# Prompt's sparse attention: three banks for turned probabilities and one for value products

## The chip, the cores and the metric

The kernel runs on one core of a Trainium2 chip (trn2). The metric is the device time of one execution in microseconds (us); lower is better. The median of three runs of the kernel before is 4322.23 us (4320.92 to 4322.81).

## What is computed

One step of a one-layer encoder for a prompt of 2048 frames (first frames of a new stream) and a sample of 8 streams with 16 frames each behind 2048 cached ones. The layer projects its input, runs two groups of eight attention heads, projects their outputs and ends with an MLP. The change concerns group A on the prompt alone:

```python
def dsa_block(q, iq, iw, qpos, k_all, v_all, ik_all, kpos, rel_bias, k_top):
    ...
    score = jnp.einsum('bth,bths->bts', iw.astype(jnp.float32) * (H_IDX ** -0.5), jax.nn.relu(dots))
    ...
    sel_score, sel = lax.top_k(score, k_top)
    ...
    logits = jnp.einsum('btkgd,btnkd->btkgn', qg, k_sel).astype(jnp.float32) * (HEAD_DIM ** -0.5) + bias
    ...
    p = jax.nn.softmax(logits, axis=-1).astype(v_sel.dtype)
    out = jnp.einsum('btkgn,btnkd->btkgd', p, v_sel)
```

An indexer scores every admissible key for every query, the top 256 keys are kept, and softmax attention runs over those. There are 8 query heads and 2 key/value heads.

## The kernel before

The program is a row of phases: input projection, prompt's dense attention (group B), **prompt's sparse attention** (`prompt_sparse_phase`, about 1180 to 2041 us of the profile), the same for the sample, output projection, MLP. Phases on either side of the sparse one are not touched. Each phase ends at a barrier of all engines, so the sparse phase takes as long as its slowest chain of work.

**Groups.** The phase goes through 32 groups (t, m): a tile t = 0 to 15 of 128 queries, and one of the two key/value heads m with its four query heads. Group number x is 2t + m. The keys are not gathered: all t + 1 blocks of 128 keys are scored and a mask takes the unselected ones out. For one group:

- TensorE (PE) multiplies queries and keys into one of four PSUM banks `ps_s` (`score_unit`, L1259 and L1260); VectorE (DVE) adds the mask and the position bias and writes logits to `probs` (L1408); ScalarE (ACT) exponentiates a head's row in place (L1344).
- For each block kb of keys, `turn(x, kb)` (L1268) transposes the probabilities of the four heads on PE, 128x128 each, into one bank `ps_t`; ACT copies that bank to one of four SBUF buffers `pT` (`copy_turned`, L1335).
- `weigh(x, kb)` (L1279) multiplies `pT` by the values into `ps_o`. Even and odd blocks go to the lower and upper 64 partitions of the bank, and all blocks of a group add up there. The profile shows one value product as two matmuls, so a pair of them is a row with x4.
- When the group's last block is in, ACT copies `ps_o` to SBUF (`finish` on ACT, L1351, 128x512), and PE adds the two halves and turns them back into a `ps_s` bank (`finish` on PE, L1289, here called the join; x8 in the profile). DVE scales the result (L1523), POOL stores it.

**PSUM.** There are eight banks: four `ps_s`, two `ps_t` (n % 2, n counting all blocks of all groups) and two `ps_o` (x % 2).

**Order.** All engines walk through one list of ticks that is computed beforehand. A tick holds score units of a group, at most one `turn` of the group before it, and steps of the indexer and of the top-256 selection for later tiles. The selection is a chain that alternates between ACT (L1357, L1363 to L1365) and DVE (L1471 to L1476, L1451 to L1464, L1421 to L1430). `turn` of a block stands in a tick k, its `weigh` in k + 2 at the earliest (LAG = 2); `weigh` is issued for two blocks at a time. If a group's last `turn` stands in tick e, ACT copies its `ps_o` in tick e + 4 and PE joins in tick e + 5 (FLAG = 5). Every engine works strictly in order. **Boundary x** below is the place where the first value products of group x follow the end of group x - 1; the result copy and the join that stand there are those of group x - 1.

**Waits that matter here.** `turn` of block n waits until ACT has copied the block that held its bank (`pT_out` at n - NTB + 1). `weigh` waits for the copy of its own block, and the first `weigh` of a group waits until the `ps_o` bank that it starts over has been copied out (`outT_out`). The join waits for the copy of its own group's `ps_o` (`outT_out` at x + 1).

Of the kernel before, what the change touches and what calls it, by code (L numbers as in the profile page):

```python
# [23 lines left out]
HD = 64  # L24
# [953 lines left out]
def prompt_sparse_phase(nc, mem, ev, d, own, ahead):  # L978

    def sb(name, shape, dt=FP32):  # L980
        return mem.sb(name + "_sp", shape, dt)

    def pb(name):
        return mem.pb(name + "_sp")

    two = range(2)
    GH = HA // KVA
    NQ, NTB, NR, NPT, LAG, FLAG = 4, 2, 10, 4, 2, 5
    ORDER = [(i, a) for a in two for i in range(4)]
    QG, SLOT, BEHIND = own.QG, own.SLOT, 2  # L990
    NEAR = 2 * P - 32
# [2 lines left out]
    keys, v = own.keys, sb("v", [P, NT, KVA * HD])  # L994
# [12 lines left out]
    pT = [sb(f"pT{i}", [P, BANK]) for i in range(NPT)]  # L1007
    outT = [slots[mem.loans.TURNED][:, (2 + i) * BANK:(3 + i) * BANK] for i in two]
# [13 lines left out]
    sign_sum, side, enough, made = sb("sign_sum", [P, 1]), sb("side", [P, 1]), sb("enough", [P, NT]), sb("made", [P, 1])  # L1022
    ps_s = [pb(f"ps_s{i}") for i in range(NQ)]
    ps_t = [pb(f"ps_t{i}") for i in range(NTB)]
    ps_o = [pb(f"ps_o{i}") for i in two]

    def index_chunks(t):
        s = (t + 1) * P
        return [(c, min(BANK, s - c)) for c in range(0, s, BANK)]

    def head_chunks(t):
        s = (t + 1) * P
        if s > BANK and s % BANK == P:
            cut = [*range(0, s - 5 * P, BANK), s - 5 * P, s - 2 * P, s]
        else:
            cut = [*range(0, s, BANK), s]
        return list(zip(cut, [b - a for a, b in zip(cut, cut[1:])]))
# [29 lines left out]
    for x in range(NX + 1):  # L1067
        scores = [("head", x, j, c) for j in range(GH) for c in range(len(head_chunks(groups[x][0])))] if x < NX else []
        turns = [(x - 1, kb) for kb in range(groups[x - 1][0] + 1)] if x else []
        n = max(len(scores), len(turns), 6)  # L1070
# [32 lines left out]
    def group_ended(k):  # L1103
        b = ticks[k]["turn"] if 0 <= k < len(ticks) else None
        return b[0] if b and b[1] == groups[b[0]][0] else None
# [4 lines left out]
    for k, tick in enumerate(ticks):  # L1110
# [11 lines left out]
        x = group_ended(k - FLAG)  # L1122
# [4 lines left out]
    def halves_used(x):  # L1127
        return HD if groups[x][0] == 0 else P
# [9 lines left out]
    @block.sync  # L1138
    def _(sp):
        def load_q(kind, n, t):  # L1140
            if n >= 1 and kind == "index":
                sp.wait_ge(ev("index_scored"), i0[indexed[n - 1] + 1])
            elif n >= 2 and kind == "head":
                sp.wait_ge(ev("head_scored"), a0[2 * (t - 1)])
            own.load_q(sp, kind, n % NBUF[kind], t)

        def load_v(q):
            rows = slice(q * BANK, (q + 1) * BANK)
            sp.dma_start(v[:, 4 * q:4 * q + 4, :], d["p_a_v"][rows, :].rearrange("(t p) e -> p t e", p=P)).then_inc(ev("v_in", q), 16)

        rel = d["rel_t"]
        sp.dma_start(near[:, :, :], bass.AP(tensor=rel.tensor, offset=REL0 - NEAR + P, ap=[[HA * RELW - 1, P], [RELW, HA], [1, NEAR]])).then_inc(ev("near_in"), 16)
        load_q("head", 1, 1)
        for q in range(4):
            load_v(q)
        load_q("index", 1, indexed[1])
        for t in range(2, NT):
            load_q("head", t, t)
            if t + 2 in indexed[2:]:
                load_q("index", indexed.index(t + 2), t + 2)  # L1160
        sp.wait_ge(ev("weighted"), c0_of[NT])
        sp.wait_ge(ahead.ev("cleared"), 1)
        ahead.load_small(sp)
        for pr in (0, 1):
            ahead.load_keys(sp, pr)
        sp.wait_ge(ev("mask_ready"), NT)
        for pr in (2, 3):
            ahead.load_keys(sp, pr)
# [52 lines left out]
    @block.tensor  # L1221
    def _(pe):
        def weigh_heads(a):
            _, t, c = a
            n, w, u = ring[a], index_chunks(t)[c][1], c0_of[t] + c
            if n >= NQ:
                name, value = released[n - NQ]
                pe.wait_ge(ev(name), value)
            pe.wait_ge(ev("weights_built"), indexed.index(t) + 1)
            pe.wait_ge(ev("relu_out"), HI * (u + 1))  # L1230
            for k, (i, half) in enumerate(ORDER):
                slot = slice(i * SLOT, (i + 1) * SLOT)
                mm = pe.matmul(ps_s[n % NQ][slot, 0:w], wsel[t % 2][:, i, half, :], relu[(HI * u + k) % NR][:, 0:w], start=(half == 0), stop=(half == 1))
            mm.then_inc(ev("weighted"), 1)

        def score_unit(a):
            n = ring[a]
            if n >= NQ:
                name, value = released[n - NQ]
                pe.wait_ge(ev(name), value)  # L1240
            if a[0] == "head":
                _, x, j, c = a
                t, m = groups[x]
                c0, w = head_chunks(t)[c]
                b, done = t % 2, "head_scored"
                of = [q[b][:, m * GH + j, :] for q in (q_hi["head"], q_lo["head"])]
                pe.wait_ge(ev("q_in_head", b), 16 * 8 * (t // 2 + 1))
            else:
                _, t, c, k = a
                c0, w = index_chunks(t)[c]  # L1250
                b, m, done = 0, 0, "index_scored"
                i, half = ORDER[k]
                own = slice(i * HI * SLOT + half, (i + 1) * HI * SLOT, 2)
                of = [q[b][:, :, :].rearrange("p h n -> p (h n)")[:, own] for q in (q_hi["index"], q_lo["index"])]
                pe.wait_ge(ev("q_in_index", b), 16 * 16 * (indexed.index(t) + 1))
            for q in range(c0 // BANK, (c0 + w - 1) // BANK + 1):
                pe.wait_ge(ev("k_in", q), 16 * 6)
            k = keys[a[0]][:, m, c0:c0 + w]
            pe.matmul(ps_s[n % NQ][:, 0:w], of[0], k, start=True, stop=False)  # L1259
            pe.matmul(ps_s[n % NQ][:, 0:w], of[1], k, start=False, stop=True).then_inc(ev(done), 1)  # L1260

        def turn(x, kb):
            n = b0[x] + kb
            pe.wait_ge(ev("probs_out"), e0[x + 1])
            if n >= NTB:
                pe.wait_ge(ev("pT_out"), n - NTB + 1)
            for j in range(GH):
                tr = pe.transpose(ps_t[n % NTB][:, j * P:(j + 1) * P], probs[x % 2][:, j, kb * P:(kb + 1) * P], ident[:, :])  # L1268
            tr.then_inc(ev("turned"), 1)

        def weigh(x, kb):
            t, m = groups[x]
            n = b0[x] + kb
            pe.wait_ge(ev("pT_out"), n + 1)
            pe.wait_ge(ev("v_in", kb // 4), 16)
            if kb == 0 and x >= 2:
                pe.wait_ge(ev("outT_out"), x - 1)
            half = slice(kb % 2 * HD, kb % 2 * HD + HD)
            pe.matmul(ps_o[x % 2][half, :], v[:, kb, m * HD:(m + 1) * HD], pT[n % NPT][:, :], start=(kb < 2), stop=(kb >= t - 1)).then_inc(ev("weighed"), 1)  # L1279

        def finish(x):
            pe.wait_ge(ev("outT_out"), x + 1)
            n = ring["final", x]
            name, value = released[n - NQ]
            pe.wait_ge(ev(name), value)
            pe.wait_ge(ev("join_in"), 32)
            r = halves_used(x)
            for j in range(GH):
                mm = pe.matmul(ps_s[n % NQ][:, j * HD:(j + 1) * HD], outT[x % 2][0:r, j * P:(j + 1) * P], join[0:r, :], start=True, stop=True)  # L1289
            mm.then_inc(ev("joined"), 1)  # L1290

        pe.wait_ge(ev("ident_in"), 16)
        waiting = []
        for k, tick in enumerate(ticks):
            for a in tick["qk"]:
                if a[0] == "sum":
                    weigh_heads(a)
                else:
                    score_unit(a)
            if tick["turn"]:  # L1300
                turn(*tick["turn"])
            b = ticks[k - LAG]["turn"] if k >= LAG else None
            if b:
                waiting.append(b)
                if len(waiting) == 2 or b[1] == groups[b[0]][0]:
                    for b in waiting:
                        weigh(*b)
                    waiting = []
            if group_ended(k - FLAG) is not None:
                finish(group_ended(k - FLAG))  # L1310

    @block.scalar
    def _(act):
# [32 lines left out]
        def finish(x):  # L1346
            act.wait_ge(ev("weighed"), b0[x + 1])
            if x >= 2:
                act.wait_ge(ev("joined"), x - 1)
            r = halves_used(x)  # L1350
            act.copy(outT[x % 2][0:r, :], ps_o[x % 2][0:r, :]).then_inc(ev("outT_out"), 1)  # L1351

        def sum_apart(t):
            w = (t + 1) * P
# [1484 lines left out]
```

## Time and profile before

| what | value |
|---|---|
| median of three runs | 4322.23 us |
| the profiled execution | 4319.72 us, of which 4317.9 us from the first to the last instruction |
| busy over the span: PE, DVE, ACT, POOL | 89%, 51%, 43%, 5% |
| sparse phase of the prompt | about 1180 to 2041 us |
| value products (L1279) | 544 matmuls, 167.0 us busy on PE |
| transposes of probabilities (L1268) | 1088 matmuls, 172.4 us busy on PE |
| copies of turned probabilities (L1335) | 272 on ACT, 157.6 us |
| copies of finished results (L1351) | 32 on ACT, 19.1 us |

A row of the timeline gives start and duration in us, the engine, the line, the operation, what is written and read, the shape and a count; in brackets, the engine's idle time before it and the line that ended the idle time. PEld rows are weight loads; they overlap with matmuls. The granted clock of TensorE is given as a share of 2.4 GHz: 1.00 or 0.50.

### The profile page before, as it was taken

To read this page: it belongs to the slowest core of one execution; us is meant where nothing else is said; L and a number is where in the kernel's file an instruction comes from. 1 tells how busy PE (TensorE), PEld (TensorE's weight loads), DVE (VectorE), ACT (ScalarE), POOL (GpSimd) and SP (SyncE) were. 2 spreads that over 40 slices of the span, in tenths; PEclk is the share of its full clock that TensorE was granted. 3 is DMA by queue.
4 is the path that set the end of the run, shared out by engine and by line. 5 is a ranking of instruction groups with operands and counts; after the bars stand their busy time and mean duration, and the time that the engine had idled before them with its cause. 6 is when DMAs were issued, how large, how long until landed. Compare 5 with 4: busy or idle time off the path is not lost. (4 is left out here: it accounts for less than half of the span.)

```text
span 4317.9 us, 58490 instructions
## 1 busy us (share of the span) xinstructions
PE 3861.5 (89%) x21510; PEld 3164.2 (73%) x21510; DVE 2219.4 (51%) x4666; ACT 1846.3 (43%) x3120; POOL 197.1 (5%) x267
## 2 busy tenths in 40 slices
PE   6999998988867888988786788799999999999998
PEld 6899986777644554554354577798988989889886
DVE  5322227777756776775386433352533525345264
ACT  4111115666655766675443422242433424334243
POOL 0000000000011110100100001000000000000000
PEclk9999998999979999999897999899999999999999
DMA  4335444533032211102797646544444444445354
GB/s 136 112 126 159 125 132 106 114 88 88 23 80 55 57 35 33 33 25 50 229 326 230 196 138 209 185 128 155 149 163 132 160 147 147 158 135 166 127 179 142
DMA packets 556546, 558.98 MB, mean 129 GB/s; under 512 B 225921, under 2 KB 457361, under 8 KB 551997
## 3 DMA queue, kind: packets, MB, share of 16 engines
q1 hardware_dynamic: 539666, 500.61, 39.1%
q0 software_dynamic: 16592, 54.55, 4.0%
q8 instruction: 178, 2.92, 0.3%
q14 instruction: 110, 0.90, 0.1%
HBM read 444.70 MB, written 110.36 MB: 129 GB/s over the span
## 5 line engine op out<-in xcount | busy, mean ns | idle before, releaser
L2693 DVE TENSOR_TENSOR w_lo<-w_raw,w_hi 128x2048 fp32r<-128x2048 f32 x191 | 437.9, 2292 | 629.9 <-ACT w_hi L2659 613.5
L2659 ACT CAST w_hi<-w_raw 128x2048 fp32r<-128x2048 f32 x191 | 364.1, 1906 | 550.8 <-PE ps_y L2644 541.6
L2623 PE MATMUL ps_u<-h_hi,w_hi 128*128 128x384 f32 (+1 forms) x1536 | 505.5, 329 | 32.3 <-DVE w_lo L2693 21.2
L2625 PE MATMUL ps_u<-h_hi,w_lo 128*128 128x384 f32 (+1 forms) x1536 | 502.8, 327 | 0.0
L2624 PE MATMUL ps_u<-h_lo,w_hi 128*128 128x384 f32 (+1 forms) x1536 | 502.8, 327 | 0.0
L2642 PE MATMUL ps_y<-w_hi,hid_hi 128*128 128x512 f32 x1088 | 423.5, 389 | 0.5 <-DVE w_lo L2693 0.4
L2644 PE MATMUL ps_y<-w_hi,hid_lo 128*128 128x512 f32 x1088 | 423.4, 389 | 0.0
L2643 PE MATMUL ps_y<-w_lo,hid_hi 128*128 128x512 f32 x1088 | 423.3, 389 | 0.0
L375 PE MATMUL ps_u<-hT_hi,wi_hi 128*128 128x436 f32 (+1 forms) x920 | 337.9, 367 | 16.3 <-DVE hT_lo L504 13.2
L377 PE MATMUL ps_u<-hT_hi,wi_lo 128*128 128x436 f32 (+1 forms) x920 | 333.2, 362 | 0.0
L376 PE MATMUL ps_u<-hT_lo,wi_hi 128*128 128x436 f32 (+1 forms) x920 | 332.5, 361 | 0.0
L2623 PEld LDWEIGHTS ps_u<-h_hi,w_hi 128*128 128x128 f32 x1536 | 292.0, 190 | 38.5 <-DVE w_lo L2693 27.4
L2624 PEld LDWEIGHTS ps_u<-h_lo,w_hi 128*128 128x128 f32 x1536 | 292.0, 190 | 0.2
L2625 PEld LDWEIGHTS ps_u<-h_hi,w_lo 128*128 128x128 f32 x1536 | 291.7, 190 | 0.0
L884 DVE TENSOR_TENSOR p_lo_fo<-ps_t_fo,p_hi_fo 128x512 fp32r<-128x512 f32 (+1 forms) x320 | 192.3, 607 | 95.7 <-ACT p_hi_fo L839 93.2
L2642 PEld LDWEIGHTS ps_y<-w_hi,hid_hi 128*128 128x128 f32 x1088 | 204.2, 188 | 43.4 <-DVE w_lo L2693 1.2
L2644 PEld LDWEIGHTS ps_y<-w_hi,hid_lo 128*128 128x128 f32 x1088 | 204.2, 188 | 42.3
L2643 PEld LDWEIGHTS ps_y<-w_lo,hid_hi 128*128 128x128 f32 x1088 | 204.2, 188 | 42.3
L839 ACT CAST p_hi_fo<-ps_t_fo 128x512 fp32r<-128x512 f32 (+1 forms) x320 | 163.1, 515 | 139.3 <-PE ps_t_fo L795 138.0
L444 ACT ACTIVATE o_hi<-ps_u 128x436 fp32r<-128x436 f32 (+1 forms) x90 | 48.0, 534 | 396.1 <-PE ps_u L377 396.1
L1408 DVE CUSTOM_DVE_ANT_0 probs_sp<-ps_s_sp,mask_sp 128x512 f32<-128x512 f32 (+4 forms) x312 | 160.4, 527 | 109.9 <-PE ps_s_sp L1260 78.2
L1335 ACT COPY pT_sp<-ps_t_sp 128x512 f32<-128x512 f32 x272 | 157.6, 587 | 101.7 <-PE ps_t_sp L1268 101.0
(302 smaller groups left out, 7487.7 us busy)
## 6 DMA issues: line engine op xcount, KB each, us to landing
w_raw<-in_w_up SPq DMA_DIRECT2D x96, 1024.0 KB, 5.5
w_raw<-in_w_down SPq DMA_DIRECT2D x96, 1024.0 KB, 4.8
loan<-in_cache_b_k SPq DMA_DIRECT2D x32, 1024.0 KB, 10.4
v_rows_b<-in_cache_b_v SPq DMA_DIRECT2D x32, 1024.0 KB, 13.2
part_hi<-o_hi SPq DMA_DIRECT2D x68, 218.0 KB, 2.0
part_lo<-o_lo SPq DMA_DIRECT2D x68, 218.0 KB, 2.2
loan_small<-in_w_in SPq DMA_DIRECT2D x18, 512.0 KB, 4.4
mx<-mixed SPq DMA_DIRECT2D x17, 512.0 KB, 6.4
```

The source lines that it names most:

```text
L375: pe.matmul(out, w_hi[b % 2][:, k, :], hT_hi[:, k, c0:c0 + w], start=(k == 0), stop=False)
L376: pe.matmul(out, w_hi[b % 2][:, k, :], hT_lo[:, k, c0:c0 + w], start=False, stop=False)
L377: mm = pe.matmul(out, w_lo[b % 2][:, k, :], hT_hi[:, k, c0:c0 + w], start=False, stop=(k == KD - 1))
L884: nc.vector.tensor_tensor(p_lo[n % NPR][:, c], ps_t[n % NTB][:, c], p_hi[n % NPR][:, c].bitcast(FP32), ALU.subtract).then_inc(ev("p_split" ...
L2623: pe.matmul(out, w_hi[s][:, c], h_hi[:, k, 0:w], start=(k == 0), stop=False)
L2624: pe.matmul(out, w_hi[s][:, c], h_lo[:, k, 0:w], start=False, stop=False)
L2625: mm = pe.matmul(out, w_lo[s][:, c], h_hi[:, k, 0:w], start=False, stop=(k == KD - 1))
L2642: pe.matmul(out, hid_hi[:, f, c], w_hi[s][:, w], start=(f == 0), stop=False)
L2643: pe.matmul(out, hid_hi[:, f, c], w_lo[s][:, w], start=False, stop=False)
L2644: mm = pe.matmul(out, hid_lo[:, f, c], w_hi[s][:, w], start=False, stop=(f == NFF - 1))
L2659: act.copy(w_hi[i % 2][:, :], raw[i % RAW][:, :]).then_inc(ev("w_hi"), 1)
L2693: nc.vector.tensor_tensor(w_lo[i % 2][:, :], raw[i % RAW][:, :], w_hi[i % 2][:, :].bitcast(FP32), ALU.subtract)\
```

## The change

One transposes' bank more, one results' bank less; eight banks as before. The first value product of group x now waits until ACT has copied out group x - 1, where it waited for group x - 2. `turn` of block n waits for the copy of block n - 3, where it waited for n - 2. All five engines issue the same instructions in the same order as before.

```diff
-    NQ, NTB, NR, NPT, LAG, FLAG = 4, 2, 10, 4, 2, 5
+    NQ, NTB, NR, NPT, LAG, FLAG = 4, 3, 10, 4, 2, 5
...
     ps_t = [pb(f"ps_t{i}") for i in range(NTB)]
-    ps_o = [pb(f"ps_o{i}") for i in two]
+    ps_o = pb("ps_o")
...
-            if kb == 0 and x >= 2:
-                pe.wait_ge(ev("outT_out"), x - 1)
+            if kb == 0 and x:
+                pe.wait_ge(ev("outT_out"), x)
             half = slice(kb % 2 * HD, kb % 2 * HD + HD)
-            pe.matmul(ps_o[x % 2][half, :], v[:, kb, m * HD:(m + 1) * HD], pT[n % NPT][:, :], start=(kb < 2), stop=(kb >= t - 1)).then_inc(ev("weighed"), 1)
+            pe.matmul(ps_o[half, :], v[:, kb, m * HD:(m + 1) * HD], pT[n % NPT][:, :], start=(kb < 2), stop=(kb >= t - 1)).then_inc(ev("weighed"), 1)
...
-            act.copy(outT[x % 2][0:r, :], ps_o[x % 2][0:r, :]).then_inc(ev("outT_out"), 1)
+            act.copy(outT[x % 2][0:r, :], ps_o[0:r, :]).then_inc(ev("outT_out"), 1)
```

## Rows read from the trace of the kernel before

**Rows 1.** The page, its first line.

```profile
span 4317.9 us, 58490 instructions
```

**Rows 2.** Windows by stage: stretch, us, busy PE PEld DVE ACT POOL (count), clock, DMA.

```profile
1330.00:1495.00 165.00, 137.19 (x741) 80.41 (x740) 122.71 (x424) 110.93 (x228) 19.84 (x24) 0.97 0.22 47
1495.00:1920.00 425.00, 377.12 (x1997) 225.02 (x1995) 295.65 (x878) 299.32 (x519) 40.07 (x45) 0.95 0.17 37
1920.00:1970.00 50.00, 39.19 (x175) 21.71 (x174) 43.91 (x103) 27.06 (x41) 0.95 (x2) 0.86 0.01 4
1970.00:2041.00 71.00, 68.37 (x379) 39.63 (x377) 27.45 (x101) 46.09 (x70) 5.59 (x5) 1.00 0.43 71
```

**Rows 3.** Waits in the phase: who waited for whom, total us, times, longest.

```profile
PE ps_s_sp L1289 <- ACT loan L1351: 25.1, 13, 7.5
...
PE ps_t_sp L1268 <- ACT pT_sp L1335: 11.0, 6, 2.8
```

**Rows 4.** Timeline at boundary 16: first value products, ACT's result copy, the join.

```profile
1530.20 1.08 PE L1279 MATMUL ps_o_sp<-pT_sp,v_sp 128*64 128x512 f32 x4
...
1530.85 0.62 ACT L1351 COPY loan<-ps_o_sp 128x512 f32<-128x512 f32 x1
...
1531.52 1.10 PE L1289 MATMUL ps_s_sp<-join_sp,loan 128*128 128x64 f32 x8 [0.25 <-ACT loan L1351]
```

**Rows 5.** Timeline at boundary 27, with ACT's next wait.

```profile
1908.81 1.08 PE L1279 MATMUL ps_o_sp<-pT_sp,v_sp 128*64 128x512 f32 x4
...
1910.95 1.10 PE L1289 MATMUL ps_s_sp<-join_sp,loan 128*128 128x64 f32 x8 [1.07 <-ACT loan L1351]
...
1914.08 0.58 ACT L1335 COPY pT_sp<-ps_t_sp 128x512 f32<-128x512 f32 x1 [0.33 <-PE ps_t_sp L1268]
```

**Rows 6.** Timeline at boundaries 15 and 23: first value products and join.

```profile
1498.96 1.08 PE L1279 MATMUL ps_o_sp<-pT_sp,v_sp 128*64 128x512 f32 x4
...
1501.69 1.10 PE L1289 MATMUL ps_s_sp<-join_sp,loan 128*128 128x64 f32 x8 [0.78 <-ACT loan L1351]
...
1761.30 1.08 PE L1279 MATMUL ps_o_sp<-pT_sp,v_sp 128*64 128x512 f32 x4
...
1764.23 1.10 PE L1289 MATMUL ps_s_sp<-join_sp,loan 128*128 128x64 f32 x8 [0.75 <-ACT loan L1351]
```

**Rows 7.** Timeline at boundaries 18 and 31: first value products, ACT's result copy.

```profile
1589.89 1.08 PE L1279 MATMUL ps_o_sp<-pT_sp,v_sp 128*64 128x512 f32 x4
...
1590.09 0.63 ACT L1351 COPY loan<-ps_o_sp 128x512 f32<-128x512 f32 x1
...
2023.51 1.08 PE L1279 MATMUL ps_o_sp<-pT_sp,v_sp 128*64 128x512 f32 x4
...
2024.13 0.60 ACT L1351 COPY loan<-ps_o_sp 128x512 f32<-128x512 f32 x1
```

**Rows 8.** Timeline at a transpose that waits for its bank, and after it.

```profile
1923.11 1.09 PE L1268 MATMUL ps_t_sp<-ident_sp,probs_sp 128*128 128x128 f32 x4 [2.78 <-ACT pT_sp L1335]
...
1924.12 1.98 PE L1279 MATMUL ps_o_sp<-pT_sp,v_sp 128*64 128x512 f32 x4
```

**Rows 9.** Timeline: the joins at boundaries 17, 19 and 21.

```profile
1558.16 1.97 PE L1289 MATMUL ps_s_sp<-join_sp,loan 128*128 128x64 f32 x8 [3.05 <-ACT loan L1351]
...
1618.95 1.94 PE L1289 MATMUL ps_s_sp<-join_sp,loan 128*128 128x64 f32 x8 [1.98 <-ACT loan L1351]
...
1691.47 1.11 PE L1289 MATMUL ps_s_sp<-join_sp,loan 128*128 128x64 f32 x8 [2.27 <-ACT loan L1351]
```

**Rows 10.** Windows behind the joins of boundaries 17, 19, 21, 25 (columns as above).

```profile
1557.60:1564.40 6.80, 6.24 (x25) 5.75 (x26) 3.38 (x14) 4.87 (x10) 0.74 (x1) 0.50 0.61 176
1619.00:1625.80 6.80, 6.80 (x22) 4.48 (x22) 2.94 (x12) 5.90 (x9) 0.74 (x1) 0.50 0.56 163
1691.50:1698.30 6.80, 6.80 (x39) 5.09 (x40) 3.87 (x17) 6.73 (x10) 0.74 (x1) 1.00 0.34 100
...
1836.00:1842.80 6.80, 6.80 (x40) 5.07 (x41) 4.33 (x15) 6.74 (x10) 0.74 (x1) 1.00 0.67 182
```

## The prediction

> **What bounds the kernel now.** The change touches one phase, so I read the windows over the phase's stages first, then the list of waits in the phase, then the timeline at each of the 31 boundaries between groups. From 1495 to 1920 us PE is busy for 377.1 of 425 us, ACT for 299.3 and DVE for 295.7; from 1970 on PE for 68.4 of 71 us; between the two, from 1920 to 1970, DVE leads with 43.9 of 50 us against PE's 39.2 [rows 2]. So PE sets the pace in most of the phase, while the selection of the top keys (a chain of ACT and DVE) sets it in places. The list of waits shows the two sides of the trade: transposes waited for a `ps_t` bank 6 times, 11.0 us in all, and joins waited for ACT's result copy 13 times, 25.1 us [rows 3]. The second row is the one to read: PE already arrives at the end of a group ahead of ACT, and two `ps_o` banks let it do the next group's first value products in that time.
>
> **What the change takes away: nothing that I can find.** At boundary 16, PE does the first two value products of group 16 from 1530.20 to 1531.27, ACT copies the result of group 15 from 1530.85 to 1531.47, and the join follows at 1531.52 after 0.25 us of idling [rows 4]. The next wait on the `ps_t` banks is the gain side. A third bank lets a transpose go one block earlier, so its price is at most the 11.0 us of the six waits [rows 3]. But at four of the six what PE does right behind the transpose is a pair of value products that need the very copy the transpose waited for: at 1923.11 the transpose starts after 2.78 us of idling and the value products follow at 1924.12 [rows 8]. With three banks the transpose moves ahead into the wait, and the value products start about 1.0 us earlier. Five of the six waits lie where the selection chain sets the pace, four of them in 1920 to 1970 [rows 2], so that 1.0 us shortens nothing. The sixth is worth 0.2 us. I put the gain at 0; its bounds are 0 and 11.0 us.
>
> **What the change adds: the first value products of a group behind the result copy.** I compared, at each of the 31 boundaries, the start of the first value products with the end of the result copy of the group before. At 17 of them the copy is done first and the new wait costs nothing; all boundaries up to 8 are among them. At 14 it is not. Where the join waits too, the new wait mostly replaces the old one, and what is lost is the work that PE used to do in that time and now does after it:
>
> - Boundaries 16, 17, 19, 21, 25 and 27 read alike: two value products, then nothing until the copy ends. At 27 PE starts them at 1908.81, idles for 1.07 us and joins at 1910.95 [rows 5]. Afterwards it would idle for 2.1 us and then need 1.08 us for the pair before it can join. Loss 1.08 us each [rows 4, 5]. At 21 and 25 the join is not what comes late next: in the 6.8 us behind it ACT is busy for 6.73 and 6.74 us [rows 10], so ACT has its own work and PE can be a us late; I count 0 there. At 27 ACT idles for 0.33 us at 1914.08 until PE's next transposes [rows 5], so there PE's delay reaches ACT, too. Four times 1.08 us is 4.3 us.
> - Boundaries 15 and 23 have one more score unit and a block of transposes between value products and join. From 1498.96 to 1501.69 are 2.73 us, of which PE idles for 0.78; from 1761.30 to 1764.23 are 2.93 us with 0.75 of idling [rows 6]. All the work between comes behind the copy: 1.95 and 2.18 us, together 4.1 us.
> - Boundaries 18, 29, 30 and 31: the join does not wait today, since the copy ends before PE gets there. At 18 the copy ends at 1590.72, 0.83 us behind the start of the value products; at 31 it ends at 2024.73, 1.22 us behind [rows 7]. With the 0.06 us from the end of the copy to PE's start (1531.47 to 1531.52 [rows 4]) that is 0.9 and 1.3 us, and 0.3 us each at 29 and 30: together 2.8 us.
> - Boundaries 9 and 11 come out at 1.5 us together by the same reading. They lie between 1330 and 1495 us, where PE is idle for 28 of 165 us and DVE busy for 123 [rows 2], more slack for PE than later on; I count 0.
>
> Sum: 4.3 + 4.1 + 2.8 = 11.2 us. The bounds from these rows are 0 (all of it absorbed by later waits) and 15 us (21, 25, 9 and 11 count as well).
>
> **The clock.** An idle stretch of PE grows by the work that used to lie ahead of it, and the clock answers to idling. Behind the join that came after 3.05 us of idling the granted clock is 0.50 (1.2 GHz) for 6.8 us, behind the one after 1.98 us too, and behind the one after 2.27 us it stays at 1.00 (2.4 GHz) [rows 9, 10]. At the low level a pair of value products takes 1.98 us [rows 8] instead of 1.08 [rows 4]. The change makes idle stretches of 2.1 to 3.4 us at boundaries 15, 21, 23, 25 and 27 where the rows show 0.75 to 2.27 us now. At 21 and 25 ACT covers it. Of the other three I take two to fall, two of three being what rows 9 show. A fall costs at most 3.4 us (6.8 us at half the clock with PE busy throughout) and less if it is shorter or meets a wait; I take 2 us each, so 4 us. Bounds: 0 and, if all five fall at full price, 17 us.
>
> **Sum.** 0 + 11.2 + 4 = 15 us. The profiled execution took 4319.7 us with a span of 4317.9 [rows 1]; it lies 2.5 us under the median of 4322.2, so on the median's scale I predict 4337 us, 0.35% slower.
>
> The trace agrees with a rule of the Trainium skill only in part: "Perfetto Trace Analysis", section "Matmuls", says that independent groups of matmuls should rotate through different PSUM banks, so that copying one out overlaps the next group's matmuls. By that rule alone all 31 later groups would pay one copy, 31 x 0.6 us [rows 7] or 18.6 us, and the sum would be 4345 us with the clock term; the timeline shows the overlap in use at 14 boundaries, and I keep to those.
>
> **Rivals.**
>
> 1. *Later waits swallow it.* PE idles for 48 us between 1495 and 1920 [rows 2], and a delay ahead of a wait for ACT or DVE costs nothing if those are not late as well. If only the plain cases (four times 1.08 us) come through, without a fall of the clock, the time is 4326.5 us: no measurable change. Against it: at 15, 16, 17, 19, 23 and 27 PE idles for ACT's copy and starts on the instant [rows 4 to 6, 9], and ACT's next wait, shown for 27, is again for PE [rows 5], so the two pass the delay on to each other. Chance 24%.
> 2. *The bank pays (faster).* If the transposes' waits are what makes ACT late, a third bank lets PE run one block ahead and the 11.0 us [rows 3] come off; with the new wait hidden, 4311 us. It decides if the value products behind a transpose do not need the copy that it waited for. Rows 8 show that they do, and the waits lie in the stretch where DVE leads. Chance 4%.
> 3. *The clock falls at every longer idle stretch.* With the five falls at full price, 17 us, and 11.2 us of delay, the time is 4350 us. For it: two of three joins of rows 9. Against: at 21 and 25 ACT has its own work to do, and the length of 2.27 us at 21 did without a fall [rows 9]. Chance 13%. The Trainium skill has a rule of this kind in "TensorE: Matmul & The Clock Gate", section "A second HAM failure mode: psum-queue depth-cycling": short idling between groups of matmuls, as PE cycles through its PSUM buffers, can make the clock swing; the falls behind boundaries 17 and 19 agree.
>
> **How the numbers follow.** The forecast, 4331 to 4345 us, has 59%. No change means within 0.2%, which is 8.6 us and about what a measurement of this kernel can tell from none. Slower is the forecast and rival 3, 72%; same is rival 1, 24%; faster is 4%. The range from 4325 to 4352 us takes in rival 1 with its four plain cases, and rival 3; it leaves out the faster case, the part of rival 1 in which next to nothing comes through, and still more falls of the clock.
>
> **What would show it.** In the changed kernel's profile the list of waits should have a new row, the first value products waiting for ACT's result copy, of 20 to 35 us in some 14 cases; the joins' 25.1 us should nearly vanish, and the transposes' 11.0 us as well. The sparse phase should be 11 to 20 us longer and all other phases as long as before. If the phase is longer by less than 8 us with the new wait at 20 us or more, rival 1 was right and the delays did not pass through ACT. If it is shorter, the bank paid, and ACT's waits for turned probabilities will have shrunk. If the clock in the phase is clearly lower, rival 3 was.

## The result and the profile after

The changed kernel takes 4342.35 us (median of 7 runs, 4335.74 to 4348.59), the kernel before 4320.62 us (median of 7, 4306.06 to 4322.81). The ratio is 1.0055 with a 95% interval of 1.0039 to 1.0070: slower by 17 to 30 us. The forecast was 4337 us, with a range of 4325 to 4352 us. As a difference the forecast was 15 us, less than the 17 us at which the interval begins.

The profiled execution took 4338.88 us, 19.2 us more than the one before. The first line of the page answers to [rows 1]:

```profile
span 4337.1 us, 58489 instructions
```

All of it lies in the phase that was changed. The first windows are of the kernel before, from the phase's first value product to its last join; the second are of the changed kernel. The columns are those of [rows 2].

```profile
1194.00:2039.20 845.20, 710.65 (x3706) 421.76 (x3705) 565.78 (x1846) 556.67 (x1044) 89.52 (x101) 0.93 0.22 45
```

```profile
1190.40:2054.70 864.30, 723.51 (x3706) 436.81 (x3705) 565.86 (x1846) 557.75 (x1044) 89.58 (x101) 0.92 0.21 44
```

The phase grew by 19.1 us. What comes ahead of it was 3.6 us shorter in this execution and what follows 3.7 us longer; no instruction was changed there. That the two cancel is chance: in the profiled executions of the other kernels, none of which changes anything ahead of the phase, it starts anywhere from 1188.7 to 1194.8 us. DVE and ACT do the same work in the same time. PE is busy for 12.9 us more with the same 3706 matmul rows, so they ran at the low clock more often, and idle for 6.2 us more. Added up over short windows, the low level fills 123 us of the phase before and 147 us of the phase after.

The waits of the changed kernel, in the columns of [rows 3]:

```profile
PE ps_o_sp L1279 <- ACT loan L1351: 35.5, 16, 4.1
...
PE ps_s_sp L1289 <- ACT loan L1351: 15.6, 5, 9.3
...
PE ps_t_sp L1268 <- ACT pT_sp L1335: 2.8, 2, 2.2
```

The new wait is there, 35.5 us at 16 places. The joins' wait fell from 25.1 to 15.6 us and the transposes' wait from 11.0 to 2.8 us. Boundary 27 of the changed kernel answers to [rows 5]:

```profile
1921.71 1.17 PE L1279 MATMUL ps_o_sp<-pT_sp,v_sp 128*64 128x512 f32 x4 [2.17 <-ACT loan L1351]
...
1922.81 1.84 PE L1289 MATMUL ps_s_sp<-join_sp,loan 128*128 128x64 f32 x8
...
1926.50 0.59 ACT L1335 COPY pT_sp<-ps_t_sp 128x512 f32<-128x512 f32 x1 [2.57 <-PE ps_t_sp L1268]
```

Value products after the copy, then the join without a wait, at 1922.81, with the copy done at 1921.56, as the prediction described it. ACT then idles for 2.57 us until PE's transposes, against 0.33 us before. Boundaries 21 and 25 went otherwise than predicted:

```profile
1693.24 1.17 PE L1279 MATMUL ps_o_sp<-pT_sp,v_sp 128*64 128x512 f32 x4 [3.38 <-ACT loan L1351]
...
1694.35 1.97 PE L1289 MATMUL ps_s_sp<-join_sp,loan 128*128 128x64 f32 x8
...
1698.16 0.58 ACT L1335 COPY pT_sp<-ps_t_sp 128x512 f32<-128x512 f32 x1 [2.16 <-PE ps_t_sp L1268]
...
1845.55 1.17 PE L1279 MATMUL ps_o_sp<-pT_sp,v_sp 128*64 128x512 f32 x4 [2.17 <-ACT loan L1351]
...
1848.76 0.59 ACT L1335 COPY pT_sp<-ps_t_sp 128x512 f32<-128x512 f32 x1 [1.10 <-PE ps_t_sp L1268]
```

ACT was busy for 6.7 of the 6.8 us behind these joins before [rows 10]. Now it idles for PE there, 2.16 and 1.10 us. The clock of the changed kernel around the new wait or right behind it, by windows at boundaries 9, 15, 21, 23, 25 and 27:

```profile
1356.40:1363.20 6.80, 6.80 (x20) 4.50 (x21) 2.56 (x13) 6.29 (x15) 0.74 (x1) 0.50 0.51 144
1499.70:1506.50 6.80, 6.80 (x25) 5.85 (x24) 2.88 (x15) 5.04 (x12) 0.74 (x1) 0.50 0.61 177
1694.30:1701.10 6.80, 6.80 (x25) 5.45 (x26) 2.76 (x10) 4.16 (x8) 0.74 (x1) 0.50 0.28 82
1769.40:1776.20 6.80, 5.69 (x19) 3.81 (x20) 0.70 (x2) 1.55 (x4) 0.00 (x0) 0.50 0.44 130
1846.70:1853.50 6.80, 6.80 (x41) 5.06 (x41) 4.35 (x15) 5.64 (x10) 0.74 (x1) 1.00 0.56 158
1922.80:1929.60 6.80, 6.80 (x33) 5.30 (x33) 2.44 (x9) 3.88 (x6) 0.74 (x1) 0.75 0.07 22
```

In the kernel before it stayed at 1.00 at boundary 21 [rows 10], and also behind the joins of 15 and 23:

```profile
1501.70:1508.50 6.80, 6.14 (x32) 4.22 (x33) 3.69 (x19) 6.67 (x14) 0.74 (x1) 1.00 0.73 188
1764.20:1771.00 6.80, 6.77 (x40) 5.05 (x42) 3.43 (x14) 5.18 (x8) 0.74 (x1) 1.00 0.50 150
```

At 21 the idle stretch grew from 2.27 to 3.38 us and the clock is low for the whole 6.8 us; the join itself takes 1.97 us instead of 1.11 [rows 9]. It falls at 9, 15 and 23 as well, and at 27 for half of the 6.8 us. At 17 and 19 it is low in both kernels. At 25, behind an idle stretch as long as that at 27, it does not.

### The profile page after: what moved, and what is told of

The parts are those of the page before. It is cut to its first block and busy times, and to the rows that moved or that the text cites. A ratio compares the mean times of both kernels' runs of the same rounds, so it can differ in the third digit from the quotient of the medians.

```text
span 4337.1 us, 58489 instructions
## 1 busy us (share of the span) xinstructions
PE 3869.6 (89%) x21510; PEld 3177.0 (73%) x21510; DVE 2219.2 (51%) x4666; ACT 1848.5 (43%) x3120; POOL 197.2 (5%) x267
```

## The experiments

Four things were open: whether the wait alone makes the price, what the third transposes' bank is worth, how much of the price is the clock, and whether the price can be avoided. Times in these comparisons are against the kernel before on the same chip, and "phase" is the window from the first value product to the last join.

### The wait alone

All banks as in the kernel before; only the wait is the changed kernel's.

```diff
-            if kb == 0 and x >= 2:
-                pe.wait_ge(ev("outT_out"), x - 1)
+            if kb == 0 and x:
+                pe.wait_ge(ev("outT_out"), x)
```

> The kernel before, with all eight banks as they were (four, two, two), and only the wait of the changed kernel added: the first value product of a group waits for the result copy of the group just before it. If this wait is the whole price of the change and the third transposes' bank is worth nothing, the phase is as long as in the changed kernel, 864 us from the first value product to the last join against 845 before (+19 us, within 4), and the ratio to the kernel before is about 1.0045 to 1.006. If the third bank pays some of the price back, this kernel is slower than the changed one by up to the 11 us of the transposes' waits (ratio up to 1.008). If the use of one single bank itself costs, and not the wait, it is as fast as the kernel before (ratio under 1.002).

Ratio 1.0041 (1.0025 to 1.0057). The profiled phase:

```profile
1194.40:2066.30 871.90, 728.23 (x3706) 436.12 (x3705) 565.87 (x1846) 557.94 (x1044) 89.46 (x101) 0.90 0.21 43
```

The wait alone makes the kernel slower by as much as the whole change, within the intervals. The profiled phase is 8 us above the 864 us that were expected and 4 us above the top of that range, with a lower clock (0.90) than any other run here.

### Two transposes' banks, one result bank

```diff
-    NQ, NTB, NR, NPT, LAG, FLAG = 4, 3, 10, 4, 2, 5
+    NQ, NTB, NR, NPT, LAG, FLAG = 4, 2, 10, 4, 2, 5
```

(against the changed kernel)

> The changed kernel with two transposes' banks in place of three (seven banks used, one result bank). Against the changed kernel it tells what the third bank is worth once the single result bank is there. Theory: 0, at most 1 us; phase +19 us within 4 against before, ratio 1.0045 to 1.006, the transposes' wait for a bank comes back with some 10 us in the list of waits. Rival (the bank pays): slower than the changed kernel by 5 to 11 us, phase +24 to +30 us.

Ratio 1.0039 (1.0026 to 1.0053), phase 861.9 us, and its transposes wait for their bank again:

```profile
PE ps_o_sp L1279 <- ACT loan L1351: 32.4, 15, 4.2
...
PE ps_t_sp L1268 <- ACT pT_sp L1335: 10.1, 5, 2.8
```

10.1 us of waits for a bank are back and the kernel is no slower than the changed one. A second run:

> The kernel with two transposes' banks and one result bank once more, beside the one with the extra products on the same chip, since the two intervals overlapped (1.0026 to 1.0053 and 1.0017 to 1.0035). Phase 862 us within 8, ratio 1.003 to 1.006.

Ratio 1.0049 (1.0030 to 1.0068), phase 870.5 us. The phase is 8.6 us longer than in the first profiled execution of the same kernel, just outside what was expected. One profiled execution of a kernel with this wait therefore tells no difference under some 9 us, and the timed ratios carry the verdicts.

### Extra work in the idle stretch

One bank is free in the kernel with two transposes' banks and one result bank. PE writes three extra value products into it ahead of the new wait, at seven boundaries.

```diff
-    ps_o = pb("ps_o")
+    ps_o, ps_fill = pb("ps_o"), pb("ps_fill")
...
+            if kb == 0 and x in (15, 17, 19, 21, 23, 25, 27):
+                for _ in range(3):
+                    pe.matmul(ps_fill[half, :], v[:, kb, m * HD:(m + 1) * HD], pT[n % NPT][:, :], start=True, stop=True)
             if kb == 0 and x:
                 pe.wait_ge(ev("outT_out"), x)
```

> As the kernel with two transposes' banks and one result bank, but ahead of the new wait at the groups 15, 17, 19, 21, 23, 25 and 27 PE does three extra value products (about 1.6 us) into the unused eighth bank, which nobody reads: extra work that lies in the idle stretch and is not part of the computation. It keeps PE busy where it would idle and leaves every wait as it is. Theory with the clock: the phase loses its extra spells at the low clock, PE's granted clock over the phase returns from 0.91 towards 0.93 and the phase is 5 to 10 us shorter than without the extra products (+9 to +14 us against before). Rival (delays alone, no clock): as long as without them, or up to 4 us longer where the extra work outlasts the idle stretch.

> The kernel with the extra value products ahead of the new wait once more. With the clock theory it is again 5 to 11 us faster than the one without them, and the time at the low clock in the phase is again 30 to 45 us less (113 against 154 us in the first pair). If it was chance, the two are within 3 us.

| | without extra products | with them |
|---|---|---|
| first pair, ratio | 1.0039 (1.0026 to 1.0053) | 1.0026 (1.0017 to 1.0035) |
| second pair, ratio | 1.0049 (1.0030 to 1.0068) | 1.0022 (1.0012 to 1.0033) |
| profiled phase | 861.9 and 870.5 us | 852.9 and 857.5 us |

The windows over the phase of the kernel without them, then of the one with them (first pair):

```profile
1194.70:2056.60 861.90, 719.25 (x3706) 433.95 (x3705) 565.92 (x1846) 557.52 (x1044) 89.53 (x101) 0.91 0.21 44
```

```profile
1194.10:2047.00 852.90, 721.55 (x3747) 425.08 (x3746) 565.82 (x1846) 557.54 (x1044) 89.60 (x101) 0.93 0.21 45
```

The kernel that does more work is faster, and its clock over the phase is back at the 0.93 of the kernel before. Added up over short windows, 154 us of the phase are at the low level without the extra products and 113 us with them; in the second pair it is 164 and 126 us. Boundary 21 of the kernel with them:

```profile
1689.23 2.79 PE L1279 MATMUL ps_fill_sp<-pT_sp,v_sp 128*64 128x512 f32 x6
...
1692.58 1.15 PE L1282 MATMUL ps_o_sp<-pT_sp,v_sp 128*64 128x512 f32 x4 [0.56 <-ACT loan L1354]
...
1693.66 1.10 PE L1292 MATMUL ps_s_sp<-join_sp,loan 128*128 128x64 f32 x8
```

(The lines are 3 further down in this kernel, so L1282, L1292 and L1354 stand for L1279, L1289 and L1351.) The extra products take 2.79 us, not the 1.6 that were expected, and PE idles ahead of the copy for 0.56 us. The window from 1693.70 on stays at 1.00:

```profile
1693.70:1700.50 6.80, 6.80 (x40) 5.09 (x40) 3.54 (x15) 6.35 (x11) 0.74 (x1) 1.00 0.31 92
```

Without the extra products PE idles for 3.38 us there in both profiled executions, and the clock did not do the same in both. First the value products of the two executions, then the windows from the join of the first execution and from the fall in the second:

```profile
1699.83 1.17 PE L1279 MATMUL ps_o_sp<-pT_sp,v_sp 128*64 128x512 f32 x4 [3.38 <-ACT loan L1351]
...
1696.79 2.16 PE L1279 MATMUL ps_o_sp<-pT_sp,v_sp 128*64 128x512 f32 x4 [3.38 <-ACT loan L1351]
```

```profile
1700.90:1707.70 6.80, 6.80 (x40) 5.05 (x39) 3.54 (x15) 6.26 (x11) 0.74 (x1) 1.00 0.24 72
...
1695.90:1702.70 6.80, 5.92 (x19) 4.04 (x20) 2.33 (x11) 3.59 (x8) 0.74 (x1) 0.50 0.43 121
```

Boundary 17 is steadier: the clock is low there in the kernel before [rows 10] and in both executions without the extra products, and 1.00 in both with them. The first execution without, then the first with:

```profile
1561.90:1568.70 6.80, 6.60 (x22) 4.73 (x23) 1.92 (x9) 3.40 (x7) 0.74 (x1) 0.50 0.60 172
```

```profile
1557.00:1563.80 6.80, 5.46 (x28) 3.11 (x27) 2.87 (x13) 5.91 (x12) 0.74 (x1) 1.00 0.64 152
```

With the extra products none of the seven boundaries has a low clock in the 6.8 us behind its join, in either execution.

In the two pairs the extra products take 0.13 and 0.27% off, 6 and 12 us, and 9.0 and 13.0 us off the profiled phase; the theory had 5 to 11. That is what the extra products are worth; it is not quite the clock's share in the price of the change, since they also do away with the falls at 17 and 19 that the kernel before had (113 us at the low level in the first pair are fewer than the 123 of before). What is left over the kernel before, 0.26 and 0.22% or 11 and 10 us, is mostly the delay itself. That is an estimate: the extra work may outlast a wait here and there, and falls behind other waits remain.

### The result copy earlier

The new wait is long because ACT's result copy stands behind ACT's exponentials and selection steps. One tick earlier:

```diff
-            if group_ended(k - FLAG + 1) is not None:
-                finish(group_ended(k - FLAG + 1))
+            if group_ended(k - FLAG + 2) is not None:
+                finish(group_ended(k - FLAG + 2))
```

In the changed kernel:

> The changed kernel with ACT's result copy one tick earlier (end of group + 3 in place of + 4): it then stands ahead of the exponentials and selection steps of that tick, which keep ACT late. Theory: the price is that ACT's copy comes 2 to 4 us behind the start of the value products; a tick earlier takes most of this away, the new wait of 35.5 us falls under 15 us, and the phase is within 5 us of the kernel before (ratio 0.999 to 1.002). Rival (ACT only pushes its other work behind, and the selection chain becomes late by the same amount): the wait shrinks but the phase stays 12 us or more above before.

Ratio 0.9996 (0.9984 to 1.0008), phase 845.4 us. The new wait went from 35.5 to 12.4 us, and the kernel is as fast as the one before:

```profile
PE ps_o_sp L1279 <- ACT loan L1351: 12.4, 6, 3.4
...
PE ps_s_sp L1289 <- ACT loan L1351: 3.7, 3, 2.6
```

The same edit in the kernel before:

> The kernel before (two result banks, two transposes' banks) with ACT's result copy one tick earlier. It asks whether the early copy is good by itself, and what the second result bank is worth once the copy is early. In the changed kernel with the early copy the new wait was still 12.4 us and the phase 845.4 us. Theory: the joins' wait of 24.4 us shrinks to some 5 us, the phase is 5 to 12 us shorter than before (833 to 840 us), ratio 0.997 to 0.999. Rival: the early copy only pushes ACT's selection steps behind, which costs what the joins gain; phase 845 us within 3, ratio 0.999 to 1.001.

Ratio 0.9988 (0.9979 to 0.9998), phase 840.5 us, just above the 840 that were expected. The joins' wait is down to 4.1 us. The early copy is good by itself, if by little. The phase here is 4.9 us shorter than that of the changed kernel with the same early copy, where 12.4 us of the new wait remain; the intervals of the two ratios overlap, so it stays open whether a rest of the price is left there.

Two ticks earlier (`k - FLAG + 3`) in the changed kernel:

> The changed kernel with ACT's result copy two ticks earlier, in the tick in which PE issues the group's last value products. Theory: the new wait vanishes (under 3 us), but ACT now waits for PE's last value products at each group's end, about 1 us at up to 31 places, and its other work is late by that; phase 845 to 860 us, ratio 0.999 to 1.004, no better than one tick earlier. Rival: PE is so far ahead of ACT at the groups' ends that ACT does not wait either; phase under 843 us, ratio under 0.999.

Ratio 0.9981 (0.9972 to 0.9990), phase 837.5 us: the time of the rival. The new wait is gone from the list. ACT does wait for PE's last value products, as the theory had it, 15.6 us at 29 places, but this does not lengthen the phase.

```profile
ACT loan L1351 <- PE ps_o_sp L1279: 15.6, 29, 3.2
...
PE ps_s_sp L1289 <- ACT loan L1351: 0.7, 1, 0.7
```

And two ticks earlier in the kernel before, where the two kernels now differ in the transposes' third bank alone:

> The kernel before (two result banks, two transposes' banks) with ACT's result copy two ticks earlier. With the copy that early no first value product waits for it in the changed kernel, so the two kernels now differ only in the transposes' third bank. If the bank is worth nothing, phase 837.6 us within 3 and ratio 0.997 to 0.999, as for the changed kernel with the same early copy (837.6 us, 0.9981). If the bank pays, this kernel is slower than that one by 4 to 11 us, with 10 to 20 us of transposes waiting for a bank that lie on the path.

Ratio 0.9985 (0.9974 to 0.9995). The windows over the phase, with two transposes' banks here and with three in the run above:

```profile
1192.80:2031.10 838.30, 708.89 (x3705) 416.64 (x3704) 564.65 (x1846) 560.02 (x1044) 89.74 (x101) 0.93 0.22 45
```

```profile
1192.20:2029.70 837.50, 710.24 (x3705) 417.85 (x3704) 564.42 (x1846) 559.25 (x1044) 89.54 (x101) 0.93 0.22 45
```

0.8 us apart, while the transposes' waits for a bank are 13.1 and 2.8 us. Ten us of waits were taken away and next to nothing of it reached the end of the phase. Part of them came back as waits of the value products for the copy of their own block, with two banks and then with three:

```profile
PE ps_o_sp L1279 <- ACT pT_sp L1335: 3.5, 3, 1.8
...
PE ps_o_sp L1279 <- ACT pT_sp L1335: 7.6, 8, 1.8
```

The last variant also moves the join, its scaling and its store a tick later (`FLAG` 6, the copy still one tick earlier than in the changed kernel):

> The changed kernel with ACT's result copy one tick earlier and the join, its scaling and its store one tick later. The joins' wait was down to 3 us with the early copy alone, so a later join has little left to take: theory phase 843 to 847 us, as with the early copy alone, ratio 0.998 to 1.001. If the order of score units and join in the ring of score banks matters, the phase moves by more than 4 us either way.

Ratio 1.0019 (1.0008 to 1.0031), phase 851.5 us: 6 us longer than with the early copy alone, so the join's place among the score units seems to matter, against the theory. Through which wait stays open.

## Why the prediction was right, point by point

The starts of the joins tell which boundaries cost what. The table counts them from the phase's first value product and gives, for each stretch of boundaries, by how many us the phase falls behind that of the kernel before. At boundary 24, for instance, the join starts at 1800.33 us before and at 1809.80 after, which is 13.1 us behind, the sum of the first four rows. "Without" and "with" are the two profiled executions each of the kernels without and with the extra products; a star marks a low clock at boundary 15, 21, 23, 25 or 27, at all of which the kernel before stays at 1.00.

| boundaries | forecast, delays alone | changed kernel | without | with |
|---|---|---|---|---|
| up to 14 | 0 | -0.8 | 1.8, 2.2 | 0.7, 1.9 |
| 15 to 20 | 6.1 | 7.7* | 7.4*, 7.5 | 2.0, 3.4 |
| 21 and 22 | 0 | 1.2* | -0.3, 3.2* | -0.7, 1.3 |
| 23 and 24 | 2.2 | 5.0* | 1.5*, 5.9* | 0.6, 0.5 |
| 25 and 26 | 0 | 1.2 | 2.7*, 1.2 | 1.4, 1.4 |
| 27 and 28 | 1.1 | 3.8* | 1.1, 2.7* | 1.3, 1.3 |
| 29 to 31 | 1.9 | 1.0 | 2.5, 2.5 | 2.5, 2.5 |

- **The gain of the third bank: 0.** Right. Without the bank, with the single result bank, the ratio is no worse (1.0039 and 1.0049 against 1.0055), and with the wait out of the way the two kernels are at 0.9985 and 0.9981, their phases 0.8 us apart. The transposes' wait fell to 2.8 us, nearly as foretold, and the value products behind them then wait more. Rival 2 is out.
- **The wait as the cause.** Right: the wait alone brings 1.0041, and with the copy two ticks earlier both the wait and the price are gone. It showed up at 16 places with 35.5 us, where 14 and 20 to 35 us were foretold. The joins' wait fell less than foretold, to 15.6 us. The longest, 9.3 us, is that of group 2 at 1234.7 us, where the join comes ahead of the next group's value products; it was among the 25.1 us of before, with 7.5 us [rows 3].
- **The delay term: 11.2 us.** About right as a sum, by the extra products that leave 11 and 10 us; in part that is luck, since its parts were off both ways. The step "at 21 and 25 the join is not what comes late next" failed at 25, where 1.2 us came through without a fall of the clock. At 21, without a fall, it was between -0.7 and 1.3 us. ACT's own work did fill the 6.8 us behind those joins, but it alternates with copies of blocks that PE has to transpose first, and ACT idled for 2.16 and 1.10 us there. A high busy share of an engine does not say that it has a us to spare ahead of its next dependent step. At 23, on the other hand, 0.6 and 0.5 us are left with the extra products, where 2.2 were counted.
- **The clock term: 4 us.** Too small. The idle stretches came out at 2.17 to 3.38 us, as foretold. The step that failed is "of the other three I take two to fall": it fell at all three (15, 23 and 27), at 21, which I had left out as covered by ACT, and at 9, and it stayed low for 6.8 us at four of the five. The "2 us each" was near: where the table has a stretch with and without a star, the star is worth 1.4 to 3.6 us on the mean. By these means the falls at 21, 23 and 27 make some 8 us in the changed kernel, an estimate from few executions; the extra products are worth 6 and 12 us. Some spells of the kernel before went away in return. Over the phase the clock went from 0.93 to 0.92 and PE's busy time grew by 12.9 us. Both terms together lie nearer to what was measured, 17 to 30 us, than the 15 us that were forecast; the time stayed in the range because that had room for more falls.
- **Rival 1** (later waits swallow it) holds ahead of 1495 us: the join at boundary 14 starts at 1478.7 us against 1483.1, 4.4 us earlier, and the phase itself had started 3.6 us earlier, so nothing of boundaries 9 and 11 was left there (in the kernel with the two and one banks 1.8 and 2.2 us were). From there to the phase's end, 15.5 us later than before, it does not hold.
- **Rival 3** (the clock falls at each of five longer idle stretches) came true at four of them, 15, 21, 23 and 27, and not at 25. Its 4350 us lie above the 4342 that were measured, since it reckoned with five falls at the full 3.4 us each; its count of falls was nearer than the forecast's.

## What to carry to other kernels

A second bank pays where PE is ahead of the engine that empties it, and the row that shows this is PE's wait for the emptying copy, not the count of waits for banks: the two result banks, with 25 us of such waits, were cover for work that the change pushed behind them, and 11 us of waits for another bank were worth nothing. Before giving an engine more buffers, look at where its copy stands in the other engine's order: with the copy two ticks earlier the changed kernel went from 1.0055 to 0.9981, and how the banks were divided no longer mattered (0.9985 with two and two). Where PE must idle for 2 to 3.4 us, reckon with the low clock behind some of these stretches: here a fall cost some 1.4 to 3.6 us where it came, an estimate, and the delay at the same boundaries between nothing and 1.4.

## What the runs showed of the hardware that was not expected

- Useless matmuls made the kernel faster: three extra value products (2.8 us at boundary 21) at each of seven boundaries took 6 and 12 us off the time. The granted clock stayed at 1.00 behind all seven, where without them it fell to 0.50 (1.2 GHz) at five of them in each profiled execution.
- The length of one idle stretch does not decide whether the clock falls. In one execution of the changed kernel, 2.17 us of idling was followed by 1.00 at boundary 25 and by 0.75 over 6.8 us at boundary 27. In two executions of one kernel, 3.38 us at boundary 21 was followed by 1.00 and by 0.50. The phases of these two differ by 8.6 us (861.9 and 870.5 us), and boundaries 21 to 24, by the table, make 7.9 of them.
